# The opening of an eight-core decoder-layer kernel: small vectors laid out by the host, another order of x tiles and weight blocks

### Which function is being tuned?

```python
def rmsnorm(x, g):
    xf = x.astype(jnp.float32)
    y = xf * lax.rsqrt(jnp.mean(xf * xf, axis=-1, keepdims=True) + RMS_EPS)
    return (y * g.astype(jnp.float32)).astype(x.dtype)
...
    h = rmsnorm(x, ln_g)                     # mixer: x is (T, 2048)
    z = h @ w_in
    q, k, v, g, bg, cg, hin = jnp.split(
        z, [R, 2 * R, 3 * R, 4 * R, 4 * R + C, 4 * R + 2 * C], axis=-1)
    q = rotary(q...)
    k = rotary(k...) * (RET_DIM ** -0.5)
    o, s_new = retention(q, k, v, s0)
...
    hm = rmsnorm(mem, ln_mem_g)              # memory tokens
    mk = (hm @ w_mk).reshape(B, N, XA_HEADS, XA_DIM)
    mv = (hm @ w_mv).reshape(B, N, XA_HEADS, XA_DIM)
```

### What does the change do?

The gains and the convolution weights, which were loaded in six transfers as rows and transposed on TensorE with a float32 identity, come as one tensor `c_gain` of 128x96 that the host has transposed. The third x buffer moves out of RX to a half of MKV, which leaves room for the rotation table `rot` to be loaded in the middle of the opening. Tiles 1 to 4 of x are issued only when named tiles or weight blocks have landed, and the first block of the second column half is issued when the third x tile has landed. The values of the first four tiles, and of the last four (it was the last two), are computed for the one column half of all four and then for the other. The two memory tiles, which stood together at places 15 and 16, stand at places 4 and 13. The permutation matrix is loaded behind the value blocks. Declarations that only follow from this (names of semaphores, views of `gains`) are left out here.

```diff
@@ -36,10 +36,10 @@
 XS = 512.0 ** -0.5
 BANKS_A, BANKS_B = (0, 1, 2), (3, 4, 5)
 
-FIRST = [("prev", t) for t in range(8)] + [("main", t) for t in range(7)] + [("mem", 0), ("mem", 1), ("main", 7), ("main", 8)]
+FIRST = [("prev", t) for t in range(4)] + [("mem", 0)] + [("prev", t) for t in range(4, 8)] + [("main", t) for t in range(4)] + [("mem", 1)] + [("main", t) for t in range(4, 9)]
 VTILES = [i for i, (kind, _) in enumerate(FIRST) if kind != "mem"]
 
-VALUES = [(i, cb) for i in VTILES[:-2] for cb in range(2)] + [(i, cb) for cb in range(2) for i in VTILES[-2:]]
+VALUES = [(i, cb) for cb in range(2) for i in VTILES[:4]] + [(i, cb) for i in VTILES[4:-4] for cb in range(2)] + [(i, cb) for cb in range(2) for i in VTILES[-4:]]
 XORDER = [6, 7, 8, 0, 1, 2, 3, 4, 5]
 
 
...
@@ -221,7 +219,6 @@
             return RX[:, o:o + n // 2].bitcast(BF16)
 
         vmain = rxb(0, 9 * 1024).rearrange("p (t c) -> p t c", t=9)
-        xload = rx(4608, 3 * D).rearrange("p (a d) -> p a d", a=3)
         kT = rxb(4608, H * T).rearrange("p (h t) -> p h t", h=H)
         rot = rx(9216, 2 * T).rearrange("p (a t) -> p a t", a=2)
         vprev = rxb(11520, 8 * 1024).rearrange("p (t c) -> p t c", t=8)
@@ -266,6 +263,7 @@
         kTp = MKV[:, 0, 0:2048].rearrange("p (a t) -> p a t", a=2)
         kda = MKV[:, 0, 2048:4096].rearrange("p (a c d) -> p a c d", a=2, c=8)
         ssf = MKV[:, 0, :].bitcast(F32).rearrange("p (s e) -> p s e", s=NSEQ)
+        xload = [rx(4608, D), rx(4608 + D, D), MKV[:, 0, :].bitcast(F32)]
         hmT = MKV[:, 1, :].rearrange("p (k t) -> p k t", k=KC)
         mkT = MKV[:, 0, :].rearrange("p (k t) -> p k t", k=KC)
         mvb = MKV[:, 1, :].rearrange("p (t d) -> p t d", t=2)
...
@@ -357,6 +354,7 @@
                 return ins
 
             def perm(r, tbs, banks):
+                w.wait_ge("d_perm", 16)
                 w.wait_ge("a_raw", r + 1)
                 w.wait_ge("v_t1", r + 1)
                 for (t0, m), b in zip(tbs, banks):
@@ -364,13 +362,7 @@
                     free[b] = (("v_t2", r + 1),)
                 ins.then_inc(S["p_pm"], 1)
 
-
-            w.wait_ge("d_gst", 96)
-            w.wait_ge("d_idf", 16)
-            e.transpose(psf(0, 96), gst[0:96, :], identf[0:96, 0:96]).then_inc(S["p_set"], 1)
-            free[0] = (("a_set", 3),)
             w.wait_ge("d_idb", 16)
-            w.wait_ge("d_perm", 16)
 
 
             norm(0)
@@ -391,9 +383,6 @@
                 free[b] = (("a_vt", k + 1),)
                 read_by[W["v", cb, 0]] = read_by[W["v", cb, 1]] = ("p_v", k + 1)
 
-
-            w.wait_ge("d_rot", 16)
-            w.wait_ge("d_tab", 48)
 
             def prev_transposes(h):
                 w.wait_ge("v_rot", 2 * h + 1)
@@ -839,15 +828,10 @@
                     w.wait_ge("v_rc", i + 1)
                     copy(xn2[:, j, :], xt, scale=stat[:, so + 2:so + 3]).then_inc(S["a_xn"], 1)
 
-            w.wait_ge("p_set", 1)
-            copy(gT[:, :, :].rearrange("p a k -> p (a k)"), psf(0, 64)).then_inc(S["a_set"], 1)
-            copy(gnT[:], psf(0, 8, 64)).then_inc(S["a_set"], 1)
-            copy(cwT[:, :, :].rearrange("p k c -> p (k c)"), psf(0, 24, 72)).then_inc(S["a_set"], 1)
-
 
             def first_norm(i):
                 w.wait_ge("d_xl%d" % (i % 3), 16 * (i // 3 + 1))
-                norm(i, xload[:, i % 3, :])
+                norm(i, xload[i % 3])
 
             first_norm(0)
             first_norm(1)
...
@@ -1151,9 +1135,9 @@
 
             for i, (kind, t) in enumerate(FIRST):
                 dst, gidx = first_dst[kind]
-                norm(i, xload[:, i % 3, :], dst, gidx, t)
-                if i == 8:
-                    w.wait_ge("v_nt", 8)
+                norm(i, xload[i % 3], dst, gidx, t)
+                if i == 9:
+                    w.wait_ge("v_nt", 9)
                     e.tensor_copy(out=hT[:, :, T:TE], in_=hprevT[:, :, TP - 2:TP]).then_inc(S["v_hc"], 1)
 
 
@@ -1486,7 +1470,6 @@
         def pool_program(e):
             w = Waits(e, S)
             e.dma_start(out=identb[:], in_=c_ident).then_inc(S["d_idb"], 16)
-            e.dma_start(out=permb[:], in_=c_perm).then_inc(S["d_perm"], 16)
 
             def spread_values(r):
 
@@ -1523,7 +1506,11 @@
                     w.wait_ge("v_st", 64)
                     w.wait_ge("a_sp", 16)
                     e.memset(q32, 0.0).then_inc(S["g_zq"], 1)
+                if key == ("v", 1, 0):
+                    w.wait_ge("d_xl2", 16)
                 load(key)
+                if key == ("v", 1, 1):
+                    e.dma_start(out=permb[:], in_=c_perm).then_inc(S["d_perm"], 16)
                 if key == ("g", 1):
                     w.wait_ge("p_kp", 8)
                     e.memset(RA2[:, 2048:4096], 0.0).then_inc(S["g_z"], 1)
@@ -1575,28 +1562,30 @@
 
         def sp_program(e):
             w = Waits(e, S)
-            e.dma_start(out=identf[:], in_=c_ident).then_inc(S["d_idf"], 16)
-
             def load_first(i):
                 if i >= 3:
                     w.wait_ge("v_xn" if (i - 3) % 2 else "a_xn", (i - 3) // 2 + 1)
                 kind, t = FIRST[i]
-                e.dma_start(out=xload[:, i % 3, :], in_=first_src[kind][t]).then_inc(S["d_xl%d" % (i % 3)], 16)
+                e.dma_start(out=xload[i % 3], in_=first_src[kind][t]).then_inc(S["d_xl%d" % (i % 3)], 16)
+
 
             load_first(0)
-            for i, g in enumerate((ln_mix_g, ln_mem_g, ln_xa_g, ln_ffn_g)):
-                e.dma_start(out=gst[16 * i:16 * i + 16, :], in_=g.rearrange("(kc p) -> kc p", p=128)).then_inc(S["d_gst"], 16)
-            e.dma_start(out=gst[64:72, :], in_=ret_gn_g.rearrange("(kc p) -> kc p", p=128)).then_inc(S["d_gst"], 16)
-            e.dma_start(out=gst[72:96, :], in_=conv_w.rearrange("k (kc p) -> (k kc) p", p=128)).then_inc(S["d_gst"], 16)
-            for i in range(1, len(FIRST)):
+            e.dma_start(out=gains[:], in_=c_gain).then_inc(S["d_gain"], 16)
+            w.wait_ge("d_xl0", 16)
+            load_first(1)
+            w.wait_ge("d_w0", 16)
+            load_first(2)
+            load_first(3)
+            w.wait_ge("d_w1", 16)
+            load_first(4)
+            w.wait_ge("d_w2", 16)
+            for i in range(5, len(FIRST)):
                 load_first(i)
-                if i == 8:
+                if i == 9:
+                    e.dma_start(out=rot, in_=c_rot).then_inc(S["d_rot"], 16)
                     e.dma_start(out=rotp, in_=c_rotp).then_inc(S["d_tab"], 16)
                     e.dma_start(out=kdec, in_=c_tabk[:, 0:8]).then_inc(S["d_tab"], 16)
                     e.dma_start(out=kdecp.rearrange("p h c -> p (h c)"), in_=c_tabk[:, 8:72]).then_inc(S["d_tab"], 16)
-            w.wait_ge("a_xn", 10)
-            w.wait_ge("v_xn", 9)
-            e.dma_start(out=rot, in_=c_rot).then_inc(S["d_rot"], 16)
             w.wait_ge("p_kp", 8)
             e.dma_start(out=tabr, in_=c_tabr).then_inc(S["d_tabr"], 16)
 
@@ -1746,8 +1735,9 @@
     state_ret, state_conv, cache_mem_k, cache_mem_v = f(state_ret), f(state_conv), f(cache_mem_k), f(cache_mem_v)
     wi = f(w_in)[0]
     shared = {
-        "ln_mix_g": f(ln_mix_g)[0], "conv_w": f(conv_w)[0], "ret_gn_g": f(ret_gn_g)[0],
-        "ln_mem_g": f(ln_mem_g)[0], "ln_xa_g": f(ln_xa_g)[0], "ln_ffn_g": f(ln_ffn_g)[0], "final_g": f(final_g),
+        "c_gain": np.ascontiguousarray(np.concatenate([f(ln_mix_g)[0], f(ln_mem_g)[0], f(ln_xa_g)[0], f(ln_ffn_g)[0], f(ret_gn_g)[0],
+                                                       f(conv_w)[0].reshape(-1)]).reshape(96, 128).T),
+        "final_g": f(final_g),
         "w_q": _blocks(wi[:, 0:1024], 16), "w_k": _blocks(wi[:, 1024:2048], 16), "w_v": _blocks(wi[:, 2048:3072], 8),
         "w_g": _blocks(wi[:, 3072:4096], 16), "w_bg": _blocks(wi[:, 4096:5120], 16), "w_cg": _blocks(wi[:, 5120:6144], 16),
         "w_hin": _blocks(wi[:, 6144:7168], 16),
```

More of the change, by code:

```diff
@@ L72 @@
 SEMS = (
-    "d_idf d_idb d_perm d_gst d_tab d_rot d_tabr d_xl0 d_xl1 d_xl2 d_sl0 d_sl1 d_ss0 d_ss1 d_srp d_sct d_mst0 d_mst1 d_sco "
[1 row of a table added]
     "d_x0 d_x1 d_x2 d_x3 d_x4 d_x5 d_x6 d_x7 d_x8 d_c0 d_c1 d_c2 d_c3 d_c4 d_c5 d_c6 d_c7 d_gbc d_y0 d_y1 "
     "d_w0 d_w1 d_w2 d_w3 d_w4 d_w5 d_w6 d_w7 d_w8 d_w9 "
-    "p_set p_nt p_v p_kp p_km p_pm p_kt p_st p_q p_g p_kd p_cs p_sc p_ros p_ro p_su p_to p_cv p_mk p_mt "
+    "p_nt p_v p_kp p_km p_pm p_kt p_st p_q p_g p_kd p_cs p_sc p_ros p_ro p_su p_to p_cv p_mk p_mt "
     "p_o p_xq p_xs p_xt p_xv p_gr p_pt p_gu p_dn "
-    "a_set a_sq a_ms a_xn a_vt a_raw a_sf a_sg a_sp a_ssb a_ros a_ro a_gr a_kd a_ktk a_on a_cg a_mst a_mkb a_mkt a_mvb "
+    "a_sq a_ms a_xn a_vt a_raw a_sf a_sg a_sp a_ssb a_ros a_ro a_gr a_kd a_ktk a_on a_cg a_mst a_mkb a_mkt a_mvb "
     "a_xq a_ex a_pT a_oT a_es a_pTs a_os a_gs a_fq a_fm "
@@ L98, in build_program @@
     ck = din("ck", [4, 8, 128, 2048]); cv = din("cv", [4, 8, 128, 2048])
[L99 to L102, removed]
+    c_gain = din("c_gain", [128, 96]); final_g = din("final_g", [D])
```

(11 more changed lines are left out.)

### What did one profiled run look like?

One profiled execution on the slowest core, in us unless ns is written; L12 is line 12 of the kernel. 1 busy time (PEld: TensorE's weight loads), 2 busy tenths in 40 slices (PEclk: granted clock), 3 DMA queues, 4 the chain that ended last, 5 costly groups with the idle time before them and its releaser, 6 DMA issues.

```text
span 2554.8 us, 33936 instructions; the slowest of 8 cores (2527.0 to 2554.8 us)
## 1 busy us (share of the span) xinstructions
PE 2276.7 (89%) x13769; PEld 1145.5 (45%) x13769; DVE 806.1 (32%) x1314; ACT 457.5 (18%) x861; POOL 138.6 (5%) x214
## 2 busy tenths in 40 slices
PE   3989988899998698996899999999989999999994
PEld 2544545455554244553445443443434435344342
DVE  1334555641222124111124224133142331422407
ACT  2541125541111122322122000000000000000003
POOL 0000021100001000011100000000000000000000
PEclk9999999999999899998999999999999999999997
DMA  7434144446657633679953333224233232333323
GB/s 184 149 98 70 34 114 125 135 122 122 124 110 123 166 66 58 116 130 162 171 91 67 69 64 66 54 46 83 50 67 66 45 72 50 66 66 63 56 59 154
DMA packets 43964, 238.40 MB, mean 93 GB/s; under 512 B 5572, under 2 KB 9252, under 8 KB 21540
## 3 DMA queue, kind: packets, MB, share of 16 engines
q0 software_dynamic: 28800, 174.14, 38.2%
q1 hardware_dynamic: 15012, 62.09, 6.9%
HBM read 389.75 MB, written 20.59 MB: 161 GB/s over the span
## 4 chain that ended last, share of the span: by engine, by line
PE 82%; DMA 9%; DVE 4%; issue 3%; ACT 1%; POOL 0%; DVEq 0%; SPq 0%; ACTq 0%; POOLq 0%
PE PS L355 47%; PE PS L791 15%; PE PS L610 8%; PE PS L389 4%; DMA SL<-ck 2%; DMA SL<-w_v 2%; DMA RX<-xp 1%; PE PS L553 1%; PE PS L346 1%; DMA SL<-w_cg 1%; DMA scs<-RX 1%; DVE RX L1458 1%; DMA SL<-cv 1%; PE PS L693 1%; DVE RA L1229 1%
## 5 line engine op out<-in xcount | busy, mean ns | idle before, releaser
L355 PE MATMUL PS<-RH,SL 128*128 128x512 bf16 x6480 | 1095.2, 329 | 12.9 <-DMA SL<-w_cg 9.7
L355 PEld LDWEIGHTS PS<-RH,SL 128*128 128x128 bf16 x6480 | 553.1, 98 | 537.8 <-issue 32.3
L791 PE MATMUL PS<-SL,RA 128*128 128x512 bf16 x1584 | 381.6, 384 | 64.0 <-DVE RX L1458 29.9
L1458 DVE TENSOR_TENSOR RX<-RX,PS 128x512 f32<-128x512 f32 x396 | 272.4, 688 | 163.7 <-PE PS L791 163.5
L791 PEld LDWEIGHTS PS<-SL,RA 128*128 128x128 bf16 x1584 | 135.3, 98 | 308.5 <-issue 198.5
L1467 DVE TENSOR_TENSOR RA<-RA,PS 128x512 bf16<-128x512 f32 x132 | 65.2, 549 | 632.6 <-PE PS L355 632.6
L1118 ACT ACTIVATE RA<-PS 128x512 f32<-128x512 f32 x132 | 55.3, 492 | 1034.7 <-PE PS L355 1034.7
L355 PE MATMUL PS<-RA,SL 128*128 128x512 bf16 (+1 forms) x976 | 183.2, 346 | 9.2 <-DMA SL<-w_k 4.7
L610 PE MATMUL PS<-SL,RA 128*128 128x512 bf16 x576 | 130.3, 388 | 31.3 <-DVE RX L1349 22.6
L828 ACT ACTIVATE RX<-PS 128x512 bf16<-128x512 f32 (+7 forms) x130 | 77.4, 621 | 377.1 <-PE PS L355 178.5
L355 PEld LDWEIGHTS PS<-RA,SL 128*128 128x128 bf16 x976 | 86.5, 99 | 97.5 <-issue 17.2
(11 more groups left out here) (177 smaller groups left out, 1360.9 us busy)
## 6 DMA issues: line engine op xcount, KB each, us to landing
SL<-w_gate POOLq DMA_DIRECT2D x22, 1024.0 KB, 8.1
SL<-w_up POOLq DMA_DIRECT2D x22, 1024.0 KB, 12.3
SL<-w_down POOLq DMA_DIRECT2D x22, 1024.0 KB, 10.9
RX<-xp SPq DMA_DIRECT2D x16, 1024.0 KB, 7.0
SL<-ck POOLq DMA_DIRECT2D x28, 512.0 KB, 10.6
SL<-cv POOLq DMA_DIRECT2D x28, 512.0 KB, 10.1
RX<-xprev SPq DMA_DIRECT2D x8, 1024.0 KB, 14.3
MKV<-sret SPq DMA_DIRECT2D x16, 512.0 KB, 4.5
```

The lines of the kernel that those rows point to most:

```text
L355: ins = e.matmul(psf(b, m), s[:, kc, 128 * c:128 * c + 128], src[:, kc, t0:t0 + m], start=kc == 0, stop=kc == KC - 1)
L791: ins = e.matmul(psf(b), hid[:, g % 2, k_, 128 * t:128 * t + 128], s[:, k_, co:co + 512], start=k_ == 0, stop=k_ == 3)
L1458: e.tensor_tensor(out=xres[:, t, 512 * cb:512 * cb + 512], in0=xres[:, t, 512 * cb:512 * cb + 512], in1=psf(b), op=ALU.add).then_inc(S["v_ ...
```

### How long did it take before?

| what | value |
|---|---|
| time, median of 3 runs | 2553.8 us (lowest 2553.3) |
| profiled execution: time, span of its slowest core | 2556.3 us, 2554.8 us |
| spans of the eight cores | 2527.0 to 2554.8 us |
| TensorE busy with matmuls, over the span | 2276.7 us (89%) |
| 0 to 50 us: TensorE busy | 11.27 us |
| 0 to 40 us, in slices of 10: share of the DMA engines busy | 0.75, 1.00, 1.01, 1.02 |
| 60 to 160 us: TensorE busy | 100.00 us |
| 160 to 180 us: TensorE busy, granted clock | 10.97 us, 0.74 |
| 180 to 200 us: TensorE busy, granted clock | 15.33 us, 0.91 |

### What was predicted before the run?

The prediction took the opening as bound by TensorE waiting for value blocks, then starved at the paired memory tiles and the key block; 13 us (head) plus 10 us (tail) off 2553.8 gave about 2531 us, range 2521 to 2543.

### What happened to the run time?

New time over old: 0.9956, so close to no change.

The changed kernel took 2543.43 us (median of 5 runs, 2542.7 to 2546.55), the kernel before 2556.5 us (median of 5, lowest 2553.3). The ratio is 0.9956, 95% interval 0.994 to 0.9972: 11 to 13 us faster, about half of the 23 us forecast, and above the range's upper end of 2543 us.

A forecast was written before the change was run, and what follows sets the result against it.

The forecast's parts named there:

- head: Opening up to 54 us: about 22 to 24 us of TensorE work done instead of 9.6, a gain of 13 us.
- tail: From 162.34 us to the key projections: 16.5 us of work took 32.7 us; the change was to gain 10 us.
- one stall of about 3.5 us: In the tail: memory tiles set apart, no longer starving TensorE together, would leave only this stall.
- Its 3 us among the last four tiles: At the opening's end: column-half order gives each norm only 4.4 us, so some 3 us of stalls come back.
- the key block's 10.68 us: Before the key projections: the key block's wait for a slot, 10.68 us, was to go.
- The early release of the key blocks' slots: In the tail: key blocks go out four units, 13.8 us, ahead of need, against two, removing the 10.68 us wait.

### Why was the prediction half right: direction and head right, the stalls at the memory tiles mis-sized?

**What the change did.** It brought the start of the key projections forward from 192.4 to 181.9 us (mean over cores), and the time from 2556.5 to 2543.4 us. The forecast was 2531 us: 13 us gained at the head (up to 54 us) and 10 at the tail (from 162 us to the keys). The main cause is at the start: TensorE has work while the value weights of the second column half are still coming in. Before, one unit ran at 32 us and the next waited for the fourth block until 45 to 47 us. Now four units of the first half run from 28.4 to 48.9 us, and on seven cores of eight the blocks of the second half have landed when they end (on core 4 the next unit waited 2.1 us, until 51.8). With the units of the first four tiles alone put back in the old order the kernel took 1.0006 times the time of before: nothing was left of the gain, and the second unit waited until 48.6 to 51.0 us, longer than the 45 to 47 us of before (traced on another chip), since the second half is issued at 29 us instead of 3. With the waits in the issue order alone taken out, the keys started at 188.5 us: 6.7 of the 10.5 us were lost. So the two work together: without those waits 3.9 us of gain are left, and without the order of units none. What the small vectors do inside the changed kernel was not run.

**The head was sized right.** The forecast was 22 to 24 us of TensorE work done by 54 us, against 9.6 before, a gain of 13 us. The trace has five sets of transposes of 0.89 us and 5.45 units of 3.46 us, 23.3 us: a gain of 13.7. That it came out so close is in part luck. Units were to start at 26 us and the second half to land at 42 to 48, which leaves at most 4 us of waiting and 24 us or more of work by 54. In fact they started at 28.4, and of the 20.5 us in which the first four ran TensorE was idle for 2.6, waiting for the norms of the next tiles.

**What failed: the stalls at the memory tiles.** The prediction took TensorE as full from 54 us to the tail and said that memory tiles set apart "leave one stall of about 3.5 us". There were two, 7.7 us behind the first memory tile (place 4, counting from 0) and 5.9 behind the second. At 62.93 us TensorE needed 16.4 us for 8.7 us of work. TensorE's and ScalarE's programs look ahead by tile number, and ScalarE prepares one new tile between two tiles' units. A memory tile has no units, so where its units would stand the program goes on to the next tile, and two tiles must be transposed ahead of one unit, of which only one is ready. The chain then runs through one thing after another: VectorE multiplies tile 5 by the gain and computes the scale of tile 6, ScalarE scales tile 6, TensorE transposes it. That is 4.75 us with TensorE idle. About 3 us more go to transposes and units at a lower clock (the transposes at 1.87 us instead of 0.89 while the granted clock was 0.50, the two units 8.83 instead of 6.91). The page TensorE: Matmul & The Clock Gate of the Trainium skill, What's actually happening, has the array's clock halved by default and released by activity; the 0.50 behind the idle stretch agrees with it.

The stall comes with the memory tile, not with the run of four units that need no new tile. Behind the second memory tile there is no such run, and 5.9 us were lost; with the first four tiles' units in the old order TensorE stood idle for the same 4.8 us behind the first, and 6.6 us were lost; and with both memory tiles moved to the end, but the run of four units kept, nothing was lost at 63 us. Letting the two engines norm tiles 5 and 6 during the second half took the first hole out: the keys started 6.8 us earlier, at 175.1 us, and the kernel took 2537.5 us, 0.9932 of before. That is the larger part of the missing 10 to 12 us, and it shows that the hole was one of program order, not of late data. The unit in question needs only tile 5, whose gain is done at 65.9 us; to put it ahead of the transposes of tile 6 was not run.

**The tail gave 7.7 us, not 10.** From 162.34 to 195.40 us before needed 33.1 us for 16.5 of work and lost 16.6: 9.0 with TensorE idle at the two memory tiles, 2.9 at the lower clock, and 4.67 for the key block:

```profile
195.40 8.59 PE L355 MATMUL PS<-RA,SL 128*128 128x512 bf16 x32 [4.67 <-DMA SL<-w_k]
```

The changed kernel, from the stall behind the second memory tile at 133.94 to 181.85 us, did ten units and five sets of transposes, 39.0 us, in 47.9: a loss of 8.9, where the forecast had some 6.5. Its 3 us among the last four tiles were right (3.0); its 3.5 at the memory tile measured 5.9, 4.1 idle and 1.8 at the lower clock, which the forecast left out. The forecast also took the key block's 10.68 us in the chain as a wait. Most of that transfer ran under two units, and TensorE's own wait was the 4.67 us. The early release of the key blocks' slots was not a net gain either: with only the last two tiles by column half, a wait of 2.1 to 4.5 us came back and the keys started at 182.0 us, as with four. Placing the memory tiles apart was no gain as a whole: with both put back together near the end the keys started at 180.9 us and the time was 2545.9 us.

**Check of the sum, and the core it was read on.** 13.7 for the head, less 7.7 for the first stall, and 7.7 for the tail are 13.7 us, and the two slowest cores' key starts differ by 13.55. The forecast was also read on the core whose opening was nearly the worst of the eight: 195.4 us against a mean of 192.4. The changed kernel's slowest core is an average one (181.85 against 181.9). Over all cores the gain is 10.5 us, and that is nearer to the 11 us of the measured ratio.

### What carries over to other kernels?

A lookahead counted in tiles fails at a tile that brings no work of its own: the next unit then needs two tiles, the feeding engines have prepared one, and the other pays a whole serial chain plus the slow clock behind it (5.9 to 7.7 us here for each memory tile set apart). Follow the forecast through every place where an input is consumed without work for it, not only through the stall that the change is aimed at. A transfer on the chain of waits is not worth its length: look for the consumer's own idle time before it. And a weight load that had TensorE waiting until 45 us was hidden here by ordering work by the part that lands first; holding other transfers back helped only together with that.

### What did the runs show that was not expected?

- Removing small transfers and a late start of ScalarE gave no gain, and the kernel came out slower: with only the vectors laid out by the host, it took 2562.95 and 2564.35 us, where seven of eight runs of the kernel before took 2556.11 to 2559.72 on the same chip and one 2580.17. The likely reason is that tiles normed sooner free buffers sooner, so that x tiles shared the DMA engines earlier with the blocks that TensorE waited for. The page DMA: Bandwidth & Descriptors of the Trainium skill, Queues, rings and completion order, says that each DMA engine takes turns between its queues packet by packet. The later landing of the fourth block (second unit at 50.3 to 52.2 us instead of 44.9 to 47.4) agrees with that, but the two traces are of two chips and no run here isolates it.
- The reverse side: with everything issued at once, the fifth x tile took 24.1 us to land, where the changed kernel's x tiles took 9.6 to 13.1 us (medians in the first 60 us). It was that tile, and not the weight blocks, that made TensorE late at the fourth unit; the blocks delayed the first unit, by 1.7 us on the mean.
- Behind the opening the eight cores differed by up to 27 us with the same program (in the changed kernel 2517.7 - 180.8 = 2336.9 us on core 5 and 2543.3 - 179.7 = 2363.6 us on core 6), more than all that the change moved. Why was not looked into.
